# Weight pieces of a routed tile spread over 38 batches of an expert stream, with a third weight buffer

## The chip, the core and the metric

One core of a Trainium2 chip runs the program once. The time is the device time of one execution, in microseconds (us). Lower is better.

## What is computed

One inference step of a hybrid decoder layer on 1024 prompt rows and 8 sample rows of width 1024. A modulated norm and one input projection feed two token mixers (chunked linear attention and dilated sliding-window attention). Their results are projected, gated and merged, and added to the input. A second norm leads to an expert layer in which every row retrieves 128 single neurons (8 heads of 16) by product keys. Cut to the part that matters here:

```
merged = sigmoid(gza) * (o_a @ w_branch_a) + sigmoid(gzb) * (o_b @ w_branch_b)
x  = x + g1 * (merged @ w_out)
h2 = rms_norm(x, norm2_g) * (1 + sc2) + sh2
q  = h2 @ peer_wq                       # then scores against two sets of 128 keys
e, gate = top 16 of the 16 x 16 best pairs, per head; softmax
a  = gelu(einsum('td,thkd->thk', h2, u[e]))
x  = x + g2 * einsum('thk,thkd->td', gate * a, v[e])
```

## The kernel before

The prompt is cut into eight tiles of 128 rows; the sample rows are a ninth, small one. The program runs in phases: modulation, input projection, the mixers' first half, the sample mixers, the routing of tiles 0 to 3, the mixers' second half, the routing of tiles 4 to 7 and of the sample, and the rest.

**The expert stream** (class `Experts`, L1183 to L1343) is a guest in the later phases. A prompt row has 128 experts and a tile of 128 rows has 128 slots, so there are 1024 slots. For each slot POOL gathers one row of 8 KB (u and v of one expert) for each of the 128 rows, 1 MB in all, into one of eight ring buffers `ex_UV` (L1222). Two slots make a batch: 512 batches, 64 to a tile. In batch q VectorE takes two dot products (L1270) and a gelu's argument, ScalarE the tanh (L1311) and, for the batch before, a diagonal of weights (L1307), and PE accumulates diagonal times v in PSUM (L1341). The last of these matmuls frees the ring buffer, and POOL waits for that before it gathers into it again (L1221). At batch 12 of a tile SP stores the finished output of the tile before, waits until it has landed, and loads the next rows (L1235 to L1241).

**Routing** (`merge_and_route`, L1346) takes a tile through 39 steps named in `HEADS` (L1152): merging, four products in 14 pieces, a norm and the scores. A piece (a0 to a3 of w_branch_a, b0 and b1 of w_branch_b, o0 to o3 of w_out, q0 to q3 of peer_wq) is four row blocks of 128 by 512 columns of a weight, 1 MB, loaded by SP into one of `WB` buffers `rt_w`; PE takes it in four matmuls, which the trace records as eight. Then 25 steps in `TAILS` (L1154) choose the experts on VectorE and write the list and the gates; POOL waits for a tile's list before its first gather (L1219).

**The order is written out** by `route_order` (L1165): the heads of tile i, the tails of tile i - 1 and the stream's batches are woven into one list, and every engine and SP's queue goes through that same list, each doing what concerns it. The heads are dealt over a number of slots, one batch of the stream behind each slot: step j of n goes to slot j * slots // n (`spread`, L1157), whatever it costs. There are 34 slots when heads and tails run together, 22 for heads alone, 24 for tails alone. Tile 0 is routed with no stream beside it. So in the first routing phase the stream gets 22, 34, 34 and 24 batches, the mixers' second half hosts 46, the second routing phase 22, four times 34, and 24, and the rest runs in the last phase.

**Piece loads.** SP asks for a piece when an earlier one of the same buffer has been used:

```
elif (step, i) in pieces and pieces[step, i] > 0 and following[pieces[step, i] - 1] is not None:
    sp.wait_ge(s["w_used"], pieces[step, i])
    load_piece(following[pieces[step, i] - 1])
```

With two buffers that is the piece after the coming one. PE waits for its piece in `product` (L1479) and reports it used (L1483). The same queue of SP carries the loads of the next tile's mixer rows (after copy_b), gates (at turn_g) and input rows (at square), and the stream's loads and stores.

Of the kernel before, what the change touches and what calls it, by code (L numbers as in the profile page):

```python
# [14 lines left out]
P = 128  # L15
# [17 lines left out]
PH, NK, DQ, TOPK = 8, 128, 128, 16  # L33
# [1106 lines left out]
PAIRS = 64  # L1140
# [6 lines left out]
LAST_STEP = BATCHES + 6  # L1147
GELU_C = float(np.sqrt(2.0 / np.pi))
PIECES = 14
WB = 2  # L1150

HEADS = ("combine1", "wexp", "turn_m", "combine2", "copy_m", "combine3", "a0", "a1", "gate", "a2", "a3", "turn_b", "copy_b", "b0", "b1", "merge1", "merge2", "turn_g",  # L1152
         "copy_g", "o0", "o1", "o2", "o3", "resid", "square", "var", "root", "norm", "turn_h", "copy_h", "q0", "q1", "q2", "q3", "copy_q", "turn_q", "copy_qT", "scores", "copy_s")
TAILS = tuple(f"keys{j}" for j in range(10)) + tuple(f"pairs{j}" for j in range(6)) + ("gexp",) + tuple(f"place{j}" for j in range(8))  # L1154


def spread(steps, tile, slots):  # L1157

    out = [[] for _ in range(slots)]
    for j, step in enumerate(steps):  # L1160
        out[j * slots // len(steps)].append((step, tile))
    return out


def route_order(T0, T1, batch):  # L1165

    order = []
    for i in range(T0, T1 + 1):
        heads = HEADS if i < T1 else ()
        tails = TAILS if i > T0 else ()  # L1170
        if batch is None and i > T0:
            order += spread(tails, i - 1, 1)[0]
            tails, batch = (), 0
        slots = 34 if heads and tails else 22 if heads else 24
        for a, b in zip(spread(heads, i, slots), spread(tails, i - 1, slots)):
            order += a + b
            if batch is not None:
                order.append(("host", batch))
                batch += 1
    return order, batch  # L1180
# [165 lines left out]
def merge_and_route(k, misc, T0, T1, host, batch):  # L1346
# [10 lines left out]
    alone = batch is None  # L1357
    w_l = [k.sem(f"{tag}w_loaded{b}") for b in range(WB + RING if alone else WB)]
    order, batch = route_order(T0, T1, batch)
    NT = T1 - T0  # L1360
    with k.phase(f"_{T0}") as f:
# [6 lines left out]
        sc = f.sb("rt_s", [P, PH, 2, NK])  # L1368
        wt = [f.sb(f"rt_w{b}", [P, 4, 512]) for b in range(WB)]
        g2n = q2  # L1370
        rs = f.sb("rt_rs", [P, 2])
        work, cand = f.sb("rt_work", [P, PH, 2 * NK]), f.sb("rt_cand", [P, PH, PAIRS])
        v = f.sb("rt_v", [P, PH, 2, TOPK])
        vi = f.sb("rt_vi", [P, PH, 2, TOPK], U32)
        vif = f.sb("rt_vif", [P, PH, 2, TOPK], BF16)
# [20 lines left out]
        buffers = wt + [t[:, :].rearrange("p (c n) -> p c n", n=512) for t in wide]  # L1396
        home = [(p + WB) % (WB + RING) if alone and p < PIECES else p % WB for p in range((T1 - T0) * PIECES)]
        turns = [home[:p + 1].count(home[p]) for p in range(len(home))]
# [518 lines left out]
def program(nc, ins, outs):  # L1917
    with ExitStack() as stack:
        k = Ctx(nc, stack, ins, outs, {n: nc.inline_tensor(a, "table_" + n).ap() for n, a in constants().items()})
        misc = stack.enter_context(nc.sbuf_tensor("misc", [P, C_W], F32))  # L1920
        with k.phase() as f:

            k.x_rows = f.sb("x_rows", [P, TILES + 1, D])
            k.win = [f.sb(f"win{u}", [P, KD, WIN]) for u in range(WIN_BUFS)]
            modulation(k, misc)
            norm_and_project(k, misc)
        k.clear_sems()
        prompt_mixers(k, misc, 0, UNITS // 2, TILES)
        k.clear_sems()
        sample_mixers(k, misc)  # L1930
        k.clear_sems()

        host = Experts(k, misc, stack)
        batch = merge_and_route(k, misc, 0, TILES // 2, host, None)
        k.clear_sems()
        batch = prompt_mixers(k, misc, UNITS // 2, UNITS, 0, host, batch)
        k.clear_sems()
        batch = merge_and_route(k, misc, TILES // 2, TILES + 1, host, batch)
        k.clear_sems()
        last_experts(k, misc, host, batch)  # L1940
        k.clear_sems()
        with nc.Block() as block:
            @block.sync
            def _(sp):
                sp.wait_ge(k.cachecopy, 16 * NS * NG)
# [32 lines left out]
```

## Time and profile before

| | us |
|---|---|
| runs shown | 5285.1, 5262.79, 5276.75 |
| median | 5276.75 |
| profiled execution | 5274.65 |
| its span | 5272.9 |
| PE busy in it | 3622.5 (69%) |
| VectorE busy | 2386.7 (45%) |
| POOL busy | 1154.5 (22%) |
| DMA moved | 1553.56 MB, mean 295 GB/s |

An engine's busy time is the union of its instructions; idle time is put down to what ended it. In the slices of the page each digit is a busy share in tenths. In a table of windows the DMA share is the mean over the core's 16 DMA engines. q0 is the queue of the gathers, q1 that of SP.

### The profile page before, as it was taken

How to read it: one execution, taken by the hardware profiler on the slowest of the kernel's cores; microseconds unless marked ns; L12 is line 12 of the kernel's file. 1: busy time of each engine (PE TensorE's matmuls, PEld its weight loads, DVE VectorE, ACT ScalarE, POOL GpSimd, SP SyncE). 2: the span in 40 equal slices, each digit the busy share in tenths (PEclk: the TensorE clock that was granted, in tenths of full speed). 3: DMA queues.
4: the chain of work that ended last, by engine and by line, in shares of the span. 5: the costliest groups of instructions: out<-in, count | busy, mean ns of one | idle time of the engine just before them, and what ended most of it. 6: DMA issues, size and time to landing. Idle time of an engine off the chain costs nothing. (4 is left out here: it accounts for less than half of the span.)

```text
span 5272.9 us, 47011 instructions
## 1 busy us (share of the span) xinstructions
PE 3622.5 (69%) x16009; PEld 1494.9 (28%) x16009; DVE 2386.7 (45%) x7000; ACT 873.9 (17%) x2448; POOL 1154.5 (22%) x1041
## 2 busy tenths in 40 slices
PE   6999999997676746666646546666666665655555
PEld 1544444444344322222213222222222111111111
DVE  1100000001444544657675543666766694665655
ACT  1100000001332001112112211111211121211111
POOL 0000000000000002323332322332333343444443
PEclk9999999998676677878878878888788876777777
DMA  8144324464233248989998988999999998999998
GB/s 284 35 165 154 140 96 149 169 236 169 84 104 140 109 179 347 387 358 396 369 397 338 398 354 348 373 392 369 389 373 387 381 416 364 421 421 421 414 420 338
DMA packets 348371, 1553.56 MB, mean 295 GB/s; under 512 B 29195, under 2 KB 101131, under 8 KB 212180
## 3 DMA queue, kind: packets, MB, share of 16 engines
q0 software_dynamic: 149184, 1082.52, 50.2%
q1 hardware_dynamic: 173462, 419.81, 22.5%
q10 hardware_dynamic: 25520, 48.68, 2.4%
q8 instruction: 106, 1.74, 0.1%
q14 instruction: 99, 0.81, 0.0%
HBM read 1472.96 MB, written 169.67 MB: 312 GB/s over the span
## 5 line engine op out<-in xcount | busy, mean ns | idle before, releaser
L1341 PE MATMUL ex_acc<-ex_UV,ex_diag 64*64 64x512 f32 x8192 | 1300.5, 762 | 947.2 <-ACT ex_diag L1307 946.9
L1222 POOL DMA_INDIRECT ex_UV<-in_peer_uv,expert_idx x1024 | 1143.4, 1117 | 2770.0 <-PE ex_acc L1341 1951.4
L1270 DVE CUSTOM_DVE_ANT_0 ex_UV<-ex_UV,ex_h 128x1024 f32<-128x1024 f32 x1024 | 1239.9, 1223 | 645.8 <-DMA ex_UV<-in_peer_uv,expert_idx 644.4
L401 PE MATMUL z_ps<-win,hT 128*128 128x464 f32 x2688 | 1055.2, 554 | 21.2 <-ACT z_stage L373 11.2
L1341 PEld LDWEIGHTS ex_acc<-ex_UV,ex_diag 64*64 64x64 f32 x8192 | 348.1, 158 | 1791.6 <-issue 1772.7
L401 PEld LDWEIGHTS z_ps<-win,hT 128*128 128x128 f32 x2688 | 510.5, 191 | 555.7 <-issue 536.5
L792 DVE TENSOR_TENSOR mx_x<-mx_G,mx_ab 128x512 f32<-128x512 f32 x8 | 5.5, 685 | 1134.1 <-PE mx_G L640 1133.9
L1482 PE MATMUL rt_G<-rt_w,rt_Tg 128*128 128x512 f32 (+1 forms) x528 | 295.2, 712 | 186.7 <-DMA rt_w<-in_w_out 93.0
L1307 ACT ACTIVATE ex_diag<-ex_eye,ex_w 128x64 f32<-128x64 f32 x1024 | 300.1, 341 | 606.2 <-DVE ex_w L1263 604.9
L1311 ACT ACTIVATE ex_u<-ex_u 128x2 f32<-128x2 f32 x512 | 103.9, 203 | 1565.3 <-DVE ex_u L1276 1551.6
L1482 PE MATMUL rt_G<-rt_w,rt_Tm 128*128 128x512 f32 (+1 forms) x384 | 216.2, 716 | 163.4 <-DMA rt_w<-in_w_branch_b 91.8
L537 POOL DMA_DIRECT2D mx_masks<-table_masks x2 | 1.3, 642 | 1289.0 <-POOLq L138 1289.0
L373 ACT COPY z_stage<-z_ps 128x464 f32<-128x464 f32 x168 | 91.4, 546 | 990.5 <-PE z_ps L401 961.0
L1482 PEld LDWEIGHTS rt_G<-rt_w,rt_Tg 128*128 128x128 f32 (+1 forms) x528 | 107.4, 214 | 378.1 <-issue 365.4
L1482 PEld LDWEIGHTS rt_G<-rt_w,rt_Tm 128*128 128x128 f32 (+1 forms) x384 | 79.2, 217 | 305.9 <-issue 305.9
L1263 DVE SCALAR_TENSOR_TENSOR ex_w<-ex_u,ex_ag 128x2 f32<-128x2 f32 x512 | 81.6, 159 | 176.6 <-ACT ex_u L1311 152.0
L1276 DVE SCALAR_TENSOR_TENSOR ex_u<-ex_t,ex_a 128x2 f32<-128x2 f32 x512 | 82.8, 162 | 17.8
L1274 DVE SCALAR_TENSOR_TENSOR ex_t<-ex_a 128x2 f32<-128x2 f32 x512 | 82.7, 161 | 17.8
L240 PE MATMUL mod_ps<-ada,cT 128*9 128x512 f32 x192 | 85.3, 607 | 0.4 <-DVE cT L218 0.4
L1270 DVE DVE_READ_ACCUMULATOR2_ANT ex_a<- 128x1 f32 x1024 | 84.0, 82 | 0.0
L847 DVE SCALAR_TENSOR_TENSOR mx_S<-mx_S,mx_EL,mx_G 128x256 f32<-128x256 f32 x64 | 27.9, 478 | 117.1 <-PE mx_G L721 117.1
L1277 DVE SCALAR_TENSOR_TENSOR ex_ag<-ex_a,expert_gate 128x2 f32<-128x2 f32 x512 | 79.0, 154 | 0.0
(325 smaller groups left out, 2617.6 us busy)
## 6 DMA issues: line engine op xcount, KB each, us to landing
out_kv_w_sample<-in_cache_kv_w SPq DMA_DIRECT2D x8, 8188.0 KB, 42.4
win<-in_w_in SPq DMA_DIRECT2D x21, 1856.0 KB, 11.4
z_scratch<-z_stage ACTq DMA_DIRECT2D x21, 1856.0 KB
rt_w<-in_w_out SPq DMA_DIRECT2D x34, 1024.0 KB, 18.5
rt_w<-in_w_branch_a SPq DMA_DIRECT2D x32, 1024.0 KB, 10.8
rt_w<-in_peer_wq SPq DMA_DIRECT2D x32, 1024.0 KB, 15.8
ada<-in_ada_w SPq DMA_DIRECT2D x12, 2048.0 KB, 7.9
mx_z<-z_scratch SPq DMA_DIRECT2D x72, 256.0 KB, 8.0
```

The costliest lines, as they stand in the source:

```text
L240: last = nc.tensor.matmul(pm[u][:, :], cT[:, c, :], w[u][:, c, :], start=(c == 0), stop=(c == KD - 1))
L373: nc.scalar.copy(zst[u][:, t, :], pz[t % NBK][:, 0:W]).then_inc(evac, 1)
L401: last = nc.tensor.matmul(pz[t % NBK][:, 0:W], hT[:, c, t * P:(t + 1) * P], w[u][:, c, :], start=(c == 0), stop=(c == KD - 1))
L1222: pool.indirect_dma_start(out=self.UV[n % RING][:, :], out_offset=None, in_=self.k.i["peer_uv"], in_offset=bass.IndirectOffsetOnAxis(ap=se ...
L1263: nc.vector.scalar_tensor_tensor(out=self.w[:, v], in0=self.u[:, v], scalar=1.0, in1=self.ag[:, v], op0=ALU.add, op1=ALU.mult).then_inc(se ...
L1270: nc.vector.tensor_tensor_reduce(out=self.U[r], in0=self.U[r], in1=self.h2[i % 2][:, :], scale=1.0, scalar=0.0, op0=ALU.mult, op1=ALU.add, ...
L1274: nc.vector.scalar_tensor_tensor(out=self.t[:, v], in0=self.a[:, v], scalar=0.044715, in1=self.a[:, v], op0=ALU.mult, op1=ALU.mult).then_i ...
L1276: nc.vector.scalar_tensor_tensor(out=self.u[:, v], in0=self.t[:, v], scalar=1.0, in1=self.a[:, v], op0=ALU.add, op1=ALU.mult).then_inc(sel ...
L1307: nc.scalar.activation(self.dg[:, r, :], self.eye[:, :], ACT.Copy, scale=self.w[:, r:r + 1]).then_inc(self.diag, 1)
L1311: nc.scalar.activation(self.u[:, v], self.u[:, v], ACT.Tanh, scale=GELU_C).then_inc(self.g_tanh, 1)
L1341: last = self.nc.tensor.matmul(self.acc[half][c:c + 64, :], self.dg[rows, r, :], self.V[r][rows, b * 512:(b + 1) * 512], start=(j == 0), s ...
L1482: last = nc.tensor.matmul(G[0:R, bank, :], T[:, off + kc, 0:R], buffers[home[p]][:, c, :], start=(kc == 0), stop=(kc == n - 1))
```

## The change

The step of a piece counts five when the heads are dealt out, any other step one. Slots: 38 with heads and tails together, 34 for heads alone in the second routing phase, still 22 in the first and 24 for tails alone. So the first routing phase hosts 22, 38, 38 and 24 batches, the second 34, four times 38, and 24. There are three weight buffers instead of two, so SP asks two pieces ahead. Tile 0's first pieces, which go to the weight buffers and the eight ring buffers, can be eleven instead of ten. The tile `rt_cand` of 64 columns a head becomes a part of `rt_work`.

```diff
-WB = 2
+WB = 3
...
+def is_piece(step):
+
+    return len(step) == 2 and step[0] in "aboq" and step[1].isdigit()
+
+
 def spread(steps, tile, slots):
 
+    cost = [5 if is_piece(step) else 1 for step in steps]
     out = [[] for _ in range(slots)]
     for j, step in enumerate(steps):
-        out[j * slots // len(steps)].append((step, tile))
+        out[sum(cost[:j]) * slots // sum(cost)].append((step, tile))
     return out
...
-        slots = 34 if heads and tails else 22 if heads else 24
+        slots = 38 if heads and tails else 22 if heads and T0 == 0 else 34 if heads else 24
...
-        work, cand = f.sb("rt_work", [P, PH, 2 * NK]), f.sb("rt_cand", [P, PH, PAIRS])
+        work = f.sb("rt_work", [P, PH, 2 * NK])
+        cand = work[:, :, NK:NK + PAIRS]
```

Slots of some steps when heads and tails run together, worked out from both forms of `spread`:

| step | of 34 before | of 38 after |
|---|---|---|
| a0 a1 a2 a3 | 5 6 7 8 | 2 4 6 8 |
| b0 b1 | 11 12 | 11 13 |
| merge1 merge2 turn_g copy_g | 13 13 14 15 | 15 16 16 16 |
| o0 o1 o2 o3 | 16 17 18 19 | 17 19 21 23 |
| resid square var root norm | 20 20 21 22 23 | 25 25 26 26 26 |
| turn_h copy_h | 24 25 | 27 27 |
| q0 q1 q2 q3 | 26 27 27 28 | 28 30 32 34 |
| copy_q turn_q copy_qT scores copy_s | 29 30 31 32 33 | 36 36 36 37 37 |

## Rows read from the trace of the kernel before

**Rows 1.** The page: the span and the DMA digits of the forty slices

```profile
span 5272.9 us, 47011 instructions
...
DMA  8144324464233248989998988999999998999998
```

**Rows 2.** Windows: stretch, length, busy us of PE, PEld, DVE, ACT, POOL, clock, DMA share, GB/s

```profile
1974.50:2160.10 185.60, 117.30 (x492) 44.09 (x492) 78.76 (x205) 28.79 (x79) 50.23 (x46) 0.80 0.90 356
2160.10:2401.60 241.50, 149.39 (x708) 53.36 (x708) 154.32 (x516) 39.38 (x118) 79.44 (x69) 0.81 0.93 377
2401.60:2631.40 229.80, 149.00 (x708) 53.00 (x708) 159.56 (x527) 44.96 (x126) 75.68 (x69) 0.84 0.94 377
3112.00:3299.20 187.20, 116.89 (x516) 44.73 (x516) 79.75 (x206) 29.48 (x82) 45.35 (x44) 0.83 0.90 353
3299.20:3539.80 240.60, 151.34 (x708) 54.59 (x708) 158.42 (x521) 45.40 (x127) 78.00 (x68) 0.82 0.94 379
3539.80:3779.50 239.70, 151.53 (x708) 53.56 (x708) 154.46 (x515) 39.27 (x118) 75.56 (x68) 0.80 0.94 378
3779.50:4012.30 232.80, 151.90 (x708) 54.21 (x708) 158.06 (x519) 44.85 (x126) 75.16 (x68) 0.81 0.97 380
4012.30:4232.00 219.70, 143.82 (x708) 35.64 (x708) 152.97 (x513) 35.65 (x117) 80.76 (x68) 0.84 0.96 387
2783.40:3112.00 328.60, 178.99 (x1237) 91.23 (x1237) 177.91 (x485) 79.73 (x277) 95.73 (x92) 0.84 0.94 368
4690.00:5190.00 500.00, 286.89 (x1576) 75.40 (x1568) 301.53 (x795) 83.60 (x305) 221.48 (x198) 0.74 1.01 418
```

**Rows 3.** Waits from 1974.5 to 4232: who, for whom, us in total, times, longest

```profile
POOL ex_UV L1222 <- PE ex_acc L1341: 1442.4, 363, 26.7
...
PE rt_G L1482 <- DMA rt_w<-in_w_out: 93.0, 18, 13.1
PE rt_G L1482 <- DMA rt_w<-in_w_branch_b: 91.8, 7, 20.5
...
PE rt_G L1482 <- DMA rt_w<-in_peer_wq: 84.5, 10, 10.8
...
PE rt_G L1482 <- DMA rt_w<-in_w_branch_a: 71.5, 13, 10.6
```

**Rows 4.** Timeline around one hole: start, length, engine, line, operation, [idle before, releaser]

```profile
2576.76 5.88 SPq L1434 DMA_DIRECT2D rt_w<-in_peer_wq  x2
...
2592.85 6.15 PE L1482 MATMUL rt_G<-rt_w,rt_Tg 128*128 128x512 f32 x8 [10.61 <-DMA rt_w<-in_peer_wq]
...
2600.32 0.94 POOL L1222 DMA_INDIRECT ex_UV<-in_peer_uv,expert_idx  x1 [19.40 <-PE ex_acc L1341]
...
2600.80 3.70 PE L1482 MATMUL rt_G<-rt_w,rt_Tg 128*128 128x512 f32 x8
```

**Rows 5.** Windows of the hole, and of the four output pieces before it

```profile
2592.00:2602.00 10.00, 9.15 (x27) 3.55 (x28) 1.62 (x5) 0.00 (x0) 1.38 (x2) 0.71 0.15 52
2480.00:2540.00 60.00, 40.01 (x180) 14.20 (x176) 37.38 (x126) 9.89 (x28) 17.80 (x17) 0.86 0.98 399
```

**Rows 6.** DMA queues from 2508 to 2526: packets, MB, share of 16 engines

```profile
q0 software_dynamic: 804, 5.83, 78.4%
q1 hardware_dynamic: 806, 1.62, 23.9%
```

**Rows 7.** The weight buffers' tile, all pieces loaded into it

```profile
DMA to landing us min/median/max: 4.8/16.0/28.5
```

**Rows 8.** Timeline of ScalarE at the root step of the third stretch

```profile
2548.21 1.28 ACT L1566 ACT_TABLE_LOAD   x1
```

**Rows 9.** Waits in the third stretch, 2401.6 to 2631.4

```profile
PE ex_acc L1341 <- ACT ex_diag L1307: 42.6, 16, 7.0
...
PE rt_G L1482 <- DMA rt_w<-in_w_out: 13.4, 3, 7.7
```

**Rows 10.** Waits of SP's queue from 1974 to 4232

```profile
SPq L1241 <- DMA out_y_prompt<-ex_y: 61.6, 4, 21.3
```

## The prediction

> **What bounds the kernel now.** I read the page first: the span is 5272.9 us, and from about the fifteenth of the forty slices on the DMA digits stand at 8 and 9 [rows 1]. From there the expert stream runs: 512 batches of two gathers of 1 MB, each batch dotted, weighed and accumulated. So the first question is what one batch costs with nothing beside it. The last hundred batches show it: 418 GB/s with DMA share 1.01, the last row of [rows 2], and 2.097 MB at that rate is 5.0 us.
>
> Then I cut the stream where its schedule changes, at the first dot product of each stretch's first batch (the 1024 dot products at L1270, counted two by two). Eight stretches carry routing heads and so weight pieces: 22 batches, 34, 34 and, after the mixers' second half, 22 and four times 34, the first eight rows of [rows 2]. They last 1776.9 us together. Their DMA shares are 0.90 to 0.97, which leaves 112.6 us of idle DMA (each length times one minus its share), and they move 665.1 MB (length times GB/s). The reader is to see that DMA is nearly full and yet 31 to 65 GB/s below the plain stream.
>
> The chain of waits says why. Over these stretches POOL waits 1442.4 us for PE's expert products, and PE waits for weight pieces four ways: 93.0, 91.8, 84.5 and 71.5 us, 340.8 us in 48 waits [rows 3]. PE works in program order, so an expert product behind a late piece is late too, its buffer of the ring stays taken, and POOL can't issue the next gather. One hole in the time line shows the whole cycle [rows 4]: PE starts a query piece at 2592.85 after 10.61 us of waiting for it; POOL, which needs the expert products behind that piece, issues its next gather at 2600.32 after 19.40 us. In between the piece has landed, no gather is under way, and DMA is busy 0.15 of the time at 52 GB/s [rows 5].
>
> A wait for a piece isn't lost as such: while PE waits, the piece itself uses the DMA. In the 60 us around the four output pieces of this tile the share is 0.98 and the rate 399 GB/s [rows 5], though PE waits 13.4 us for such pieces in that stretch [rows 9]. What is lost is the restart: two buffers mean that only one more piece can be loading when PE starts again.
>
> **The change part by part.** *Spacing.* With a piece counted as five steps and 38 slots, pieces come two slots apart (2, 4, 6, 8; 11, 13; 17 to 23; 28 to 34), where they came one apart (5 to 8, 11, 12, 16 to 19, 26 to 28). Is two slots enough? With both queues full, gathers take 5.83 MB and SP's queue 1.62 MB in 18 us, that is 324 and 90 GB/s [rows 6]. A piece of 1.05 MB then needs 11.7 us, a batch 6.5 us, so two slots are 13 us: a piece just fits. Today's median landing is 16.0 us [rows 7], over two slots of today's spacing.
>
> *Third buffer.* A piece is asked for when the third one before it is used up, some 26 us ahead, and two loads stay queued when PE restarts. Both edits act on the same wait, so I count them together. The bounds of the gain: if only idle DMA is filled, up to the 0.98 of [rows 5], 112.6 - 0.02 x 1776.9 = 77.0 us; if the eight stretches' 665.1 MB all move at 399 GB/s, 1776.9 - 1667.0 = 109.9 us. Both rows bear on it equally; I take the middle, 93 us.
>
> *Thirty-six more batches beside pieces.* 4 more in six stretches and 12 more in the second 22-slot one leave the plain stream, 2.097 MB / 418 GB/s = 5.02 us each, for 2.097 MB / 399 GB/s = 5.26 us: 9 us lost.
>
> *The first stretch keeps 22 slots.* Its queue cannot carry 14 pieces in 22 x 6.5 = 143 us at 90 GB/s (12.9 MB, and 14.7 are due). Its share of the 109.9 is 185.6 - 66.1 / 0.399 = 20 us; half of it is taken back, 10 us (bounds 0 and 20).
>
> *SP's queue.* At batch 12 of each expert tile SP stores a finished tile and waits for it to land before it goes on: 61.6 us in 4 waits, 21.3 at most [rows 10]. Piece loads stand behind it in program order. These batches were at slots 20, 22 and 18 of stretches with pieces; they come to slots 16, 2, 28 and 16, ahead of pieces, and the store now queues behind two pieces. What is late next is the third piece, and with it PE. Bounds: 0 and 4 x 21.3 = 85 us; since that queue moves bytes meanwhile and two pieces are already in, I take 10 us.
>
> *Steps packed together.* Single steps now share slots: merge2, turn_g and copy_g in 16, var, root and norm in 26, copy_q, turn_q and copy_qT in 36. A square root's table load is 1.28 us [rows 8], and in slot 26 VectorE waits for it, the next dots behind it. In eight stretches that is 10 us if nothing covers it. What covers it is the ring, four batches of 6.5 us; how much of that is ahead of PE at that moment no row shows, so the bounds are 0 and 10. I take 5 us; what it costs when the cover is gone is the last rival.
>
> *cand inside work.* The candidates lie in `work` instead of a tile of their own. Every reader and writer is on VectorE and already in that order, so no wait and no instruction is added: nothing, and nothing to hide. *The routing of tile 0, run alone,* may hold eleven pieces instead of ten: one more transfer, 1.05 MB / 399 GB/s = 2.6 us either way; counted as zero.
>
> Sum: 93 - 9 - 10 - 10 - 5 = 59 us. The profiled execution took 5274.65 us, 1.75 more than its span; that makes 5215.65. The median shown is 2.1 above that execution, so about 5218.
>
> Two rules of the Trainium skill speak against a gain. The output pieces' products take 3.70 us for eight when PE has been running, and the eight that start at 2592.85 took 6.15 us [rows 4], with a granted clock of 0.71 there against 0.86 over the 60 us of the output pieces [rows 5]; spacing pieces out might spread the slow form. The skill's "TensorE: Matmul & The Clock Gate", section "HAM oscillation — how this bites in real kernels", advises to keep matmuls together rather than let DMA waits part them. By it all 112 pieces at 2.45 us more would be 274 us of PE time; by the rows PE is busy some 150 of 240 us [rows 2], so it lies beside the DMA and I price it at nothing. The other rule is the first rival's.
>
> **The rivals.** *(1) DMA is the bound and stays as it is.* For: shares of 0.90 to 0.97 already, and PE's waits are time in which pieces move. Then the holes come back elsewhere and the time is that of before, 5277. The skill's "DMA: Bandwidth & Descriptors", section "Where 436 GB/s comes from", states a limit near 358 GB/s for HBM to SBUF; by it 377 to 387 is past the limit and nothing is left to gain. The trace disagrees: 418 GB/s for 500 us on this core [rows 2]. Chance 0.13.
>
> *(2) The spacing doesn't do what it says:* pieces still come late. SP's queue also carries a tile's mixer rows, gates and inputs, 2.9 MB by their shapes on top of 14.7, and 90 GB/s over 38 x 6.3 = 239 us is 21.5 MB: little room after a delay. Half the waits stay, half the 59 us is gained: 5248, about on the edge. Chance 0.17, split evenly.
>
> *(3) Fuller recovery,* 110 us and nothing given back: 5167. Chance 0.07.
>
> *(4) Packed steps drain the ring.* At slots 16, 26, 27, 36 and 37 a round of PE and ScalarE holds up PE's expert products. In today's third stretch PE's longest wait for its diagonal is 7.0 us, in 16 waits of 42.6 us [rows 9]. If half of such a wait came through at each of 5 slots in 8 stretches, 3.5 x 40 = 140 us against a gain of 59: 5358. It decides only where such a wait is longer than what the ring holds ahead; the mixers, which pack such rounds into every batch, still keep a share of 0.94, though at 368 GB/s [rows 2]. Chance 0.08.
>
> **How the numbers follow.** The forecast has 0.55. A measurement of this kernel can tell about 0.5% (26 us) from no change. Faster by more: 0.55 + 0.07 + half of (2), 0.08, is 0.70. Within: 0.13 + 0.09 = 0.22. Slower: 0.08. The range holds the forecast with its bounds, (1) and (2): 5165 to 5278, leaving out (4) and the far half of (3).
>
> **What would show it.** Right: PE's 340.8 us of waits for pieces fall below 120; DMA shares in the 38-batch stretches at 0.97 or more with 395 GB/s or over; no batch of 15 us or more beside pieces. Wrong: the waits gone but the rate still near 378 (then 1); the waits still above 200 (2); POOL's wait for PE no shorter, with ScalarE's copies and PE's turns ahead of it at slots 16, 26 or 36 (4).

## The result, and the profile after

The changed kernel takes 5135.85 us (median of four runs, 5119.65 to 5142.48), the kernel before in the same runs 5278.11. The ratio is 0.973, with a 95% interval of 0.9698 to 0.9762: some 142 us less, where 59 were forecast. The direction was as forecast, and so in the main was the mechanism; the size was not, and the time lies below the stated range.

The page of the profiled execution, the span and the DMA digits, which answer to [rows 1]:

```profile
span 5140.7 us, 47007 instructions
...
DMA  8054335455322456999998999999999999899998
```

The windows of the eight stretches with pieces and of a plain stretch, in the columns of [rows 2] (the first is still 22 batches, the fourth 34, the others 38):

```profile
1982.20:2144.40 162.20, 108.34 (x486) 41.34 (x484) 79.48 (x201) 27.99 (x78) 51.68 (x45) 0.84 1.02 411
2144.40:2385.20 240.80, 161.44 (x776) 56.99 (x772) 166.94 (x547) 42.76 (x130) 85.79 (x76) 0.84 1.02 415
2385.20:2618.50 233.30, 158.77 (x780) 55.09 (x772) 171.89 (x559) 48.58 (x138) 85.36 (x77) 0.84 1.00 405
...
3104.00:3328.90 224.90, 152.15 (x708) 54.71 (x706) 120.88 (x308) 44.89 (x127) 75.43 (x67) 0.83 1.02 415
3328.90:3571.40 242.50, 159.17 (x780) 56.35 (x772) 166.97 (x548) 42.65 (x130) 83.51 (x77) 0.85 1.02 414
3571.40:3815.00 243.60, 160.09 (x772) 56.26 (x768) 170.54 (x552) 48.68 (x139) 88.28 (x76) 0.84 1.01 411
3815.00:4055.70 240.70, 161.56 (x784) 57.16 (x776) 166.32 (x546) 42.66 (x129) 90.43 (x77) 0.85 1.00 401
4055.70:4284.10 228.40, 153.76 (x780) 39.46 (x772) 168.81 (x551) 45.05 (x138) 88.95 (x77) 0.85 1.00 405
...
4600.00:5060.00 460.00, 263.89 (x1456) 69.13 (x1456) 278.44 (x734) 80.30 (x285) 204.07 (x182) 0.73 1.01 420
```

Read the last two columns. The share is 1.00 to 1.02 in every stretch, as in the plain stream, where it was 0.90 to 0.97; the rates are 401 to 415 GB/s, where they were 353 to 387. The eight last 1816.4 us together. Before they lasted 1776.9 us with 36 batches fewer, and 36 batches of 5.02 us make that 1957.6: 141 us gained. Elsewhere the profiled execution lost a little (the first stretch began 7.7 us later, and the mixers' second half took 335.1 us instead of 328.6), so the two spans differ by 132.2 us, while the medians differ by 142. The first stretch alone, with the same 22 batches, went from 185.6 to 162.2 us.

The waits over these stretches, which answer to [rows 3]:

```profile
POOL ex_UV L1228 <- PE ex_acc L1347: 1391.9, 431, 26.6
...
PE rt_G L1489 <- DMA rt_w<-in_w_out: 13.6, 4, 8.8
...
PE rt_G L1489 <- DMA rt_w<-in_peer_wq: 11.5, 2, 9.9
PE rt_G L1489 <- DMA rt_w<-in_w_branch_b: 2.0, 1, 2.0
```

PE's waits for pieces fell from 340.8 us in 48 to 27.0 in 7. POOL's wait for PE hardly fell, 1442.4 to 1391.9 us: an issuer that runs ahead of a full ring waits in any case, so that row was no sign of a loss.

### The profile page after: what moved, and what is told of

It is laid out like the page before. It is cut to its first block and busy times, and to the rows that moved or that the text cites. A ratio compares the mean times of both kernels' runs of the same rounds, so it can differ in the third digit from the quotient of the medians.

```text
span 5140.7 us, 47007 instructions
## 1 busy us (share of the span) xinstructions
PE 3610.1 (70%) x16009; PEld 1498.7 (29%) x16009; DVE 2391.6 (47%) x7000; ACT 876.0 (17%) x2448; POOL 1169.2 (23%) x1041
## 5 line engine op out<-in xcount | busy, mean ns | idle before, releaser
L1347 PE MATMUL ex_acc<-ex_UV,ex_diag 64*64 64x512 f32 x8192 | 1318.8, 771 | 1057.6 <-ACT ex_diag L1313 1057.4
L1228 POOL DMA_INDIRECT ex_UV<-in_peer_uv,expert_idx x1024 | 1158.0, 1131 | 2620.5 <-PE ex_acc L1347 1799.2
L1489 PE MATMUL rt_G<-rt_w,rt_Tg 128*128 128x512 f32 (+1 forms) x536 | 266.3, 643 | 27.8 <-DMA rt_w<-in_w_out 13.6
L1489 PE MATMUL rt_G<-rt_w,rt_Tm 128*128 128x512 f32 (+1 forms) x384 | 201.9, 674 | 57.3 <-ACT rt_Tm L1555 45.5
```

What stands on the lines that cost most here:

```text
L1228: pool.indirect_dma_start(out=self.UV[n % RING][:, :], out_offset=None, in_=self.k.i["peer_uv"], in_offset=bass.IndirectOffsetOnAxis(ap=se ...
L1347: last = self.nc.tensor.matmul(self.acc[half][c:c + 64, :], self.dg[rows, r, :], self.V[r][rows, b * 512:(b + 1) * 512], start=(j == 0), s ...
L1489: last = nc.tensor.matmul(G[0:R, bank, :], T[:, off + kc, 0:R], buffers[home[p]][:, c, :], start=(kc == 0), stop=(kc == n - 1))
```

## The experiments

Theories: the **buffer** theory, that the loss was the empty DMA behind a late piece, which a third load in flight fills; the **spacing** theory, that pieces came faster than their queue can carry and had to be spaced; and, for the end, that the stretches are now **full with transfers** and nothing else counts.

**Third buffer alone.**

```diff
 # kernel before
-WB = 2
+WB = 3
...
-        work, cand = f.sb("rt_work", [P, PH, 2 * NK]), f.sb("rt_cand", [P, PH, PAIRS])
+        work = f.sb("rt_work", [P, PH, 2 * NK])
+        cand = work[:, :, NK:NK + PAIRS]
```

> The kernel before with three weight buffers (and the candidates inside the work tile) and nothing else: old slots, every step counted alike. Buffer theory: the loss was the empty DMA between a late piece and the next gather, and a third load in flight fills it. Then most of the 142 us is gained here: 5135 to 5180, and PE's waits for pieces fall from 340 to under 100 us. Spacing theory: beside a full ring the pieces' queue moves 90 GB/s, one piece in 11.7 us, and four pieces asked for in four batches (26 us) are late with any small number of buffers. Then less than half is gained: 5210 to 5260, with PE's waits still over 200 us.

Measured: 5157.18 us, ratio 0.9754 (0.9727 to 0.9781). The time is that of the buffer theory, the waits are nearly those of the spacing theory: 189.6 us in 36, more than the buffer theory allowed. Three of the four rows of its waits, and three of its eight windows:

```profile
PE rt_G L1483 <- DMA rt_w<-in_w_out: 95.5, 17, 10.3
...
PE rt_G L1483 <- DMA rt_w<-in_peer_wq: 47.0, 8, 6.6
PE rt_G L1483 <- DMA rt_w<-in_w_branch_b: 28.1, 6, 7.1
```

And the windows:

```profile
1982.60:2144.90 162.30, 112.94 (x492) 42.41 (x492) 78.99 (x204) 28.91 (x79) 50.69 (x46) 0.85 1.02 408
2144.90:2368.10 223.20, 149.10 (x708) 53.20 (x708) 154.58 (x516) 39.42 (x118) 75.26 (x68) 0.82 1.01 408
...
3245.20:3466.90 221.70, 148.10 (x708) 52.67 (x708) 158.72 (x520) 45.40 (x127) 79.26 (x68) 0.84 1.01 410
```

Its eight stretches, with the same batches as before, last 1643.5 us, 133 less than before, at shares of 0.98 to 1.02. The changed kernel gained 141 there. So of the 21 us that this kernel is behind the changed one, 8 lie in these stretches; as much again lies in the mixers' second half, which no edit here touches (343.1 us here, 335.1 there).

Its time line at two output pieces shows how both can hold, first on PE, then on POOL:

```profile
2250.63 5.54 PE L1483 MATMUL rt_G<-rt_w,rt_Tg 128*128 128x512 f32 x8 [7.45 <-DMA rt_w<-in_w_out]
...
2267.33 5.73 PE L1483 MATMUL rt_G<-rt_w,rt_Tg 128*128 128x512 f32 x8 [9.28 <-DMA rt_w<-in_w_out]
```

POOL, over the same stretch:

```profile
2257.50 0.94 POOL L1222 DMA_INDIRECT ex_UV<-in_peer_uv,expert_idx  x1 [12.69 <-PE ex_acc L1341]
...
2274.38 0.94 POOL L1222 DMA_INDIRECT ex_UV<-in_peer_uv,expert_idx  x1 [14.71 <-PE ex_acc L1341]
```

PE waits 9.28 us for a piece and POOL 14.71 us before its next gather, much as at the hole of [rows 4]. But in the ten microseconds around it the share is 0.76, as their window shows:

```profile
2266.00:2276.00 10.00, 8.67 (x27) 3.40 (x28) 0.86 (x5) 0.20 (x1) 1.31 (x2) 0.73 0.76 286
```

against 0.15 at [rows 5]. The two holes are behind different pieces, and what differs is how much is queued behind them. At [rows 4] PE waits for the last piece but one of the first routing phase, and after the two loads shown there SP issues none until 2765.12. Behind the last piece of each phase the third buffer leaves a hole too, though PE's waits of 6.61 and 6.42 us are shorter there:

```profile
2548.76 6.66 PE L1483 MATMUL rt_G<-rt_w,rt_Tg 128*128 128x512 f32 x8 [6.61 <-DMA rt_w<-in_peer_wq]
...
4090.12 5.60 PE L1483 MATMUL rt_G<-rt_w,rt_Tg 128*8 128x512 f32 x8 [6.42 <-DMA rt_w<-in_peer_wq]
```

The shares around them are 0.47 and 0.28 (the windows, the second hole first):

```profile
4089.00:4099.00 10.00, 8.88 (x40) 2.00 (x40) 3.25 (x9) 2.18 (x6) 1.66 (x2) 0.74 0.28 109
2550.00:2560.00 10.00, 10.00 (x51) 3.81 (x50) 5.27 (x16) 2.23 (x7) 2.65 (x3) 0.76 0.47 170
```

A piece that can be compared in both kernels is the second of w_branch_b in the second stretch. In the kernel before PE waits 20.47 us for it, with the third buffer 3.86 us:

```profile
2251.14 6.33 PE L1482 MATMUL rt_G<-rt_w,rt_Tm 128*128 128x512 f32 x8 [20.47 <-DMA rt_w<-in_w_branch_b]
...
2213.28 5.37 PE L1483 MATMUL rt_G<-rt_w,rt_Tm 128*128 128x512 f32 x8 [3.86 <-DMA rt_w<-in_w_branch_b]
```

The share in the ten microseconds from there on is 0.14 before and 1.02 with the third buffer:

```profile
2251.00:2261.00 10.00, 8.21 (x24) 2.95 (x24) 3.35 (x3) 0.00 (x0) 1.87 (x2) 0.72 0.14 38
...
2213.00:2223.00 10.00, 7.25 (x24) 2.54 (x24) 8.75 (x27) 0.79 (x3) 1.88 (x2) 0.83 1.02 415
```

So a wait for a piece is not what costs; DMA with nothing to do is. This run settles it, together with the slots without the weighting below, where 120.3 us of waits cost nothing.

**Spacing alone.**

```diff
 # changed kernel
-WB = 3
+WB = 2
```

> The changed kernel with two weight buffers: new slots, pieces counted five, two batches apart. Spacing theory: a piece asked for 13 us ahead just lands, so most is gained: 5140 to 5190, PE's waits for pieces under 120 us. Buffer theory: a load that waits behind the gates or the mixer rows in the same queue makes its piece late, and without a third load the DMA runs empty each time: 5210 to 5260.

Measured: 5170.28 us, ratio 0.9778 (0.9749 to 0.9806). The time is that of the spacing theory, with more waits than it allowed, 163.8 us in 35. So either edit alone brings most of it, 124 us and 111 against the kernel before in these runs (5281.09), and the two together 142, not their sum. The eight stretches of this run last 1846.9 us, again 111 less than 1957.6. With two buffers the first and the fourth stretch stay the least full, as three of its windows show:

```profile
1975.30:2145.40 170.10, 110.05 (x482) 42.01 (x484) 79.32 (x200) 28.21 (x78) 44.69 (x44) 0.82 0.98 391
2145.40:2388.40 243.00, 160.83 (x776) 57.48 (x772) 167.04 (x548) 42.77 (x130) 86.17 (x76) 0.84 1.01 410
3119.00:3350.00 231.00, 148.83 (x705) 54.91 (x706) 120.36 (x308) 44.90 (x127) 74.48 (x67) 0.82 0.99 398
```

**Slots without the weighting.**

```diff
 # changed kernel
-    cost = [5 if is_piece(step) else 1 for step in steps]
+    cost = [1 for step in steps]
```

> The changed kernel with every step counted alike: 38, 22 and 34 slots, three buffers, but pieces again one batch apart in fours. It tells whether the slots alone do it. Spacing theory: pieces bunch as before, so it is like the kernel before with three buffers, within 20 us of that run. Buffer theory: 5135 to 5165, like the changed kernel.

Measured: 5137.79 us, ratio 0.9721 (0.9695 to 0.9747), the time of the changed kernel. PE waits 120.3 us in 27 for its bunched pieces and nothing is lost by it. It lies within 20 us of the third buffer alone as well, so the time alone parts the theories poorly; the waits beside an unchanged time speak for the buffers.

**The weighting without the slots.**

```diff
 # changed kernel
-        slots = 38 if heads and tails else 22 if heads and T0 == 0 else 34 if heads else 24
+        slots = 34 if heads and tails else 22 if heads else 24
```

> The changed kernel with the old slots, 34, 22 and 24: pieces counted five, three buffers, 1.8 batches apart in the long stretches and 1.2 in both short ones. If what counts is that the pieces come evenly, and DMA is full either way, the slots are worth little: 5135 to 5160. If two batches to a piece are needed (11.7 us a piece against 11.6 us), the eight stretches fall back by half: 5180 to 5220.

Measured: 5139.6 us, ratio 0.9723 (0.9697 to 0.9748). Two batches to a piece aren't needed, and even the second stretch of 22 slots is full, 159.8 us where it was 187.2, as its windows show:

```profile
1979.20:2141.20 162.00, 109.03 (x486) 41.33 (x484) 79.58 (x200) 28.00 (x78) 48.64 (x45) 0.83 1.02 412
...
3068.50:3228.30 159.80, 114.63 (x507) 42.97 (x509) 80.11 (x203) 29.60 (x81) 46.15 (x42) 0.86 1.02 412
```

**A quarter of each piece.** Does anything but bytes bound the new stretches?

```diff
 # changed kernel, and the kernel before
-                    sp.dma_start(buffers[home[p]][:, :, :], piece_source(p)).then_inc(w_l[home[p]], 16)
+                    n = 4 if turns[p] == 1 else 1
+                    sp.dma_start(buffers[home[p]][:, 0:n, :], piece_source(p)[:, 0:n, :]).then_inc(w_l[home[p]], 16)
```

> The changed kernel, but every piece that goes into a buffer used before loads only one of its four row blocks (0.26 MB instead of 1.05; the other blocks hold an older piece, so the products of those 112 pieces are of other weights). All matmuls, waits and slots stay. Theory that the eight stretches are now full with transfers and nothing else: 112 x 0.786 MB = 88 MB less at the 413 GB/s of those stretches, 213 us less, some 5 of it in the routing of tile 0 alone: 4920 to 4945. Theory that a chain of engines has taken over (VectorE's dots, PE waiting for the diagonal): less than half of it, over 5030.

Measured: 4923.49 us (two runs), 212 us below the changed kernel's median, where 213 were expected of a full DMA (the kernel before was 8 us faster in these runs, so it may be 204). The stretches stay full with shorter pieces, as two of its windows show:

```profile
1981.90:2118.70 136.80, 105.22 (x477) 40.29 (x480) 79.36 (x200) 27.89 (x78) 45.92 (x44) 0.87 1.01 415
2118.70:2333.20 214.50, 152.20 (x777) 53.89 (x773) 166.59 (x548) 42.75 (x130) 89.31 (x76) 0.87 1.00 412
```

> The kernel before with the same cut: 114 pieces load a quarter and compute with mostly older weights. Pieces can then hardly be late. If late pieces and the empty DMA behind them are all that the two kernels differ in, it comes to within 20 us of the changed kernel with the same cut, 4920 to 4960. If the old slots cost by themselves (steps and pieces of PE in one heap), it stays 40 us or more above it.

Measured: 4965.76 us (two runs), 42 us above the other. That is just on the side of the second reading, but not for its reason alone: 83.7 us of PE's waits for pieces remain, and the two stretches of 22 slots, first and third of these windows, are the least full:

```profile
1980.80:2131.40 150.60, 109.03 (x492) 41.13 (x492) 78.95 (x205) 28.91 (x79) 48.94 (x46) 0.86 0.92 368
2131.40:2328.80 197.40, 143.46 (x708) 51.61 (x708) 154.03 (x515) 39.39 (x118) 77.36 (x68) 0.86 0.99 403
3000.10:3150.50 150.40, 109.47 (x516) 42.18 (x516) 79.87 (x207) 29.60 (x82) 47.14 (x44) 0.90 0.92 368
```

These two hold some 27 of the 42 us: 150.6 us against 136.8 in the run above, and 150.4 against 197.5 less twelve batches of 5.02. Most of PE's waits for pieces, 52.7 us in 5, are for pieces of w_branch_b. In program order the next tile's mixer rows (1.3 MB by their shapes) are loaded just before the second of them, on the same queue. In the first stretch that piece is issued at 2020.39, right behind those rows, and PE starts it at 2037.42 after a wait of 11.32 us. That the rows make it late was only argued; no run moved those loads.

**More slots, and less weighting.**

```diff
 # changed kernel: the first of two kernels
-        slots = 38 if heads and tails else 22 if heads and T0 == 0 else 34 if heads else 24
+        slots = (46 if T0 else 38) if heads and tails else 22 if heads and T0 == 0 else 34 if heads else 24
 # changed kernel: the second
-    cost = [5 if is_piece(step) else 1 for step in steps]
+    cost = [3 if is_piece(step) else 1 for step in steps]
```

> The changed kernel with 46 instead of 38 slots in the four long stretches of the second routing phase. If those stretches are full with transfers, moving 32 more batches beside the same pieces changes nothing: 5125 to 5150. If spacing still has something to give, 10 to 20 us less; if packed steps or a late tile cost, more than 5160.

> The changed kernel with a piece counted three steps instead of five: pieces 1.7 slots apart and the other steps less packed. The prediction's price of packed steps (5 us, bounds 0 and 10) would come back here: 5125 to 5135. If packing costs nothing and the third buffer absorbs the closer pieces: 5130 to 5145, the same. If 1.7 batches are too few for a piece: 5150 to 5170.

Measured: 5130.34 us, ratio 0.9733 (0.9716 to 0.9749), and 5137.7 us, ratio 0.9752 (0.9736 to 0.9768). Neither can be told from the changed kernel. A stretch of 46 batches is as full as one of 38, in two windows of the first kernel:

```profile
3327.50:3610.10 282.60, 185.30 (x908) 61.72 (x900) 190.89 (x611) 49.08 (x154) 107.00 (x93) 0.80 1.02 415
3610.10:3894.30 284.20, 176.75 (x904) 60.63 (x900) 194.67 (x616) 54.98 (x163) 101.13 (x93) 0.85 1.01 410
```

No kernel here that loads its pieces whole is faster than the changed one by more than its scatter. A fourth buffer was not tried. The 46 batches hosted by the mixers, which no kernel alters, took between 323.8 and 343.1 us in these ten profiled executions (328.6 in the one before, 335.1 after); differences of some 15 us between single profiles mean nothing, and why that phase varies stays open.

## Why the prediction was right in kind and wrong in size

*What bounds the kernel, and what is lost.* Right in the main: "What is lost is the restart" is what the third buffer alone shows, with 189.6 us of waits left and shares of 0.98 to 1.02. The hole that the forecast chose for it doesn't show it: at [rows 4] no further piece is loading because the phase has none left, not because there are only two buffers. The hole at 2251 us, where pieces are still to come, does.

*Third buffer, the bounds of the gain.* This is the step that failed. The forecast set the ceiling at 399 GB/s and a share of 0.98 [rows 5] and so the gain at 77 to 109.9 us. But that window had a hole of its own in it, in its last two of forty slices of 1.5 us:

```profile
GB/s 426 416 421 421 416 423 416 397 411 423 406 419 423 401 415 408 421 429 401 408 433 411 401 416 414 419 415 406 418 406 427 404 380 407 408 421 436 416 191 16
```

[rows 6], used in the same part for the queues' shares, moves 7.45 MB in 18 us, 414 GB/s, with pieces and gathers side by side. A full DMA also reads more than 1: 1.01 in [rows 2], and 102.3% in [rows 6]. Against 1.02 the eight stretches lacked 148 us of transfers (112.6 + 0.02 x 1776.9), not 112.6, and not the 77 to which the forecast cut it down. At 414 the eight stretches' 665.1 MB take 1607 us, 170 us less than they took. The changed kernel moves its eight stretches at 409.6 GB/s on the mean (the windows' bytes over their length). At that rate 665.1 MB take 1624 us: the 93 should have stood at 153. Less 4 us for the added batches, and 8 for 3.3 MB of other transfers that now fall into these stretches (the two stretches of 24 batches move 3.1 MB less), that is the 141 measured. The third buffer alone already gained 133 us in the eight stretches, past the forecast's upper bound of 109.9.

*Thirty-six more batches.* Right in kind; at 409.6 GB/s it is 5.12 us a batch against 5.02, 4 us instead of 9.

*The first stretch.* Wrong: it was to give back half of 20 us and gave nothing back. The forecast took 90 GB/s as what SP's queue can carry in any case. The kernel before contradicts that: in its first stretch the queue carried 18.10 MB in 185.6 us, 98 GB/s. And 22 x 6.5 = 143 us is shorter than the 166 us that the stretch's 66.1 MB take at the forecast's own 399 GB/s; in 166 us 90 GB/s carry 14.9 MB, enough for the 14.7. In the changed kernel the queue carried 18.08 MB in the 162.2 us of that stretch, 112 GB/s, while the gathers moved 292 GB/s instead of 324, as the DMA queues of that stretch show (packets, MB, share):

```profile
q0 software_dynamic: 6505, 47.39, 70.7%
q1 hardware_dynamic: 8355, 18.08, 29.4%
```

A queue's share holds while the other is full; what the two move together is what is bounded.

*SP's queue and packed steps.* 10 and 5 us were taken off. SP does wait longer for the stored rows, 90.4 us in 5 waits, 23.9 at most, but pieces that are already in cover it: PE's waits for pieces are 27.0 us in all, and that bounds it. Packed steps cost nothing that the run with less weighting could tell. As 153 less 4 and 8 already makes the 141 measured, nothing is left over for these two terms. So too little was put down as gain and too much was taken off, and the two errors added up.

*The rivals.* (1), that DMA stays as it is, fell: 411 GB/s in the first stretch. By the limit near 358 GB/s that the Trainium skill's "DMA: Bandwidth & Descriptors", section "Where 436 GB/s comes from", gives for HBM to SBUF, nothing was to gain; the trace disagrees a second time, with 415 GB/s in mixed stretches. (2), late pieces, fell with the 27.0 us, but its premise fell too: late pieces needn't cost. (3), fuller recovery at 5167, was nearest and still short, as it took the same ceiling. (4), packed steps, fell as well: PE's waits for its diagonal did grow, from 514.0 us in 171 to 702.4 in 249 over these stretches and what lies between them, but with shares of 1.00 to 1.02 nothing was lost by it. The forecast read the rule to keep matmuls together (the Trainium skill's "TensorE: Matmul & The Clock Gate", section "HAM oscillation — how this bites in real kernels") as one by which spaced pieces would be slower, and priced it at nothing. They are faster, a mean of 643 ns for an instruction of w_out and peer_wq that took 712 before. The rule is about DMA waits between matmuls, and the change took such waits away: the idle time before these instructions fell from 186.7 us to 27.8. Eight of them took 6.15 us after a wait and 3.70 without one [rows 4], so that is probably why the mean fell; no run tests it by itself. The profile's group of that line (busy us, mean ns, idle before), before and after:

```profile
L1482 PE MATMUL rt_G<-rt_w,rt_Tg 128*128 128x512 f32 (+1 forms) x528 | 295.2, 712 | 186.7 <-DMA rt_w<-in_w_out 93.0
...
L1489 PE MATMUL rt_G<-rt_w,rt_Tg 128*128 128x512 f32 (+1 forms) x536 | 266.3, 643 | 27.8 <-DMA rt_w<-in_w_out 13.6
```

The profiled executions show what the forecast listed as signs of being right: waits below 120 us, shares over 0.97, and 401 to 415 GB/s where 395 were asked for. The third sign, no batch of 15 us or more, was met narrowly: one batch of the first stretch took 14.97 us; none in the other seven took over 11.1.

## What to carry to other kernels

A stall on the engine is worth what the bound resource leaves undone meanwhile: look at the transfers during the wait, not at the wait. Take the ceiling of a mixed stretch from its cleanest microseconds and check it against what a full resource reads elsewhere in the same trace; a window with one hole in it hid 10 to 15 GB/s here, and with them 43 to 60 us of the gain. Where two edits remove the same idle time, either may bring most of it, so their gains are not added.

## What was not expected of the hardware

Gathers of 8 KB rows and pieces of 2 KB rows in two queues together moved 401 to 415 GB/s, 409.6 on the mean, nearly the 418 to 420 of the gathers alone. When both queues were full they split by packets, 804 to 806 [rows 6], and where the gathers moved less, 292 GB/s, SP's queue moved more, 112, with the sum still at 411 in that stretch.
